# The next tile's gate sums of the mLSTM heads, spread over three chunks of VectorE's program

### What does this kernel compute?

```python
def mlstm_chunk(q, k, v, ig, logf, C0, n0, m0):
    b = jnp.cumsum(logf, axis=-1)                       # the gate sums
    D = jnp.where(causal, b[..., :, None] - b[..., None, :] + ig[..., None, :], -jnp.inf)
    inter = b + m0[..., None]
    m = jnp.maximum(jnp.max(D, axis=-1), inter)         # the maxima
    w_intra = jnp.exp(D - m[..., None])                 # the differences
    w_inter = jnp.exp(inter - m)
    s = jnp.einsum('bhtd,bhsd->bhts', q, k) * w_intra
    num = jnp.einsum('bhts,bhse->bhte', s, v) + w_inter[..., None] * jnp.einsum('bhed,bhtd->bhte', C0, q)
    den = jnp.sum(s, axis=-1) + w_inter * jnp.einsum('bhd,bhtd->bht', n0, q)
    h = num / jnp.maximum(jnp.abs(den), jnp.exp(-m))[..., None]
    ...
```

### What was edited?

`dve_gate_sums` keeps the scan (and, in the last tile, the samples' sums) and the copy of the carry. The sum of input gate and cumulated gate, the maxima, the running reference and the samples' maxima go into a new function, `dve_gate_maxima`; `dve_gate_rows` keeps the differences. For tile t + 1 they stand in VectorE's list after chunk s = 0, 1 and 2; before, the first function stood after s = 1 and the second after s = 2. Every operation stays, with its operands.

```diff
@@ dve_gate_sums
         dve.wait_ge(dve.done, dve.n)
-        v.tensor_copy(out=fcar[:], in_=R3[:, npr - 1:npr]).then_inc(dve.done, dve.tick())
-        v.tensor_tensor(out=R1[:, 0:n], in0=R1[:, 0:n], in1=R3[:, 0:n], op=ALU.add).then_inc(dve.done, dve.tick())
-        dve.wait_ge(dve.done, dve.n)
-        v.tensor_reduce(out=mx[:, 0:nck], in_=R1[:, 0:npr].rearrange("p (s t) -> p s t", t=w), axis=AX,
-                        op=ALU.max).then_inc(dve.done, dve.tick("mx", l, t))
-
-    def dve_gate_rows(l, t):
+        v.tensor_copy(out=fcar[:], in_=R3[:, npr - 1:npr]).then_inc(dve.done, dve.tick("fs", l, t))
+
+    def dve_gate_maxima(l, t):
...
+        dve.wait_ge(dve.done, dve.at("fs", l, t))
+        v.tensor_tensor(out=R1[:, 0:n], in0=R1[:, 0:n], in1=R3[:, 0:n], op=ALU.add).then_inc(dve.done, dve.tick())
+        dve.wait_ge(dve.done, dve.n)
+        v.tensor_reduce(out=mx[:, 0:nck], in_=R1[:, 0:npr].rearrange("p (s t) -> p s t", t=w), axis=AX,
+                        op=ALU.max).then_inc(dve.done, dve.tick("mx", l, t))
         dve.wait_ge(dve.done, dve.at("mx", l, t))
         v.tensor_tensor_scan(out=mref[:, m_at + 1:m_at + 1 + nck], data0=mx[:, 0:nck], data1=mx[:, 0:nck],
                              initial=mref[:, m_at:m_at + 1], op0=ALU.max, op1=ALU.max).then_inc(dve.done, dve.tick())
...
         dve.wait_ge(dve.done, dve.n)
+        dve.note("mref", l, t)
+
+    def dve_gate_rows(l, t):
...
+        dve.wait_ge(dve.done, dve.at("mref", l, t))
         v.tensor_tensor(out=dcr[:, 0:nck], in0=mref[:, m_at:m_at + nck], in1=mref[:, m_at + 1:m_at + 1 + nck],
                         op=ALU.subtract).then_inc(dve.done, dve.tick("dcr", l, t))
...
@@ dve_heads
         dve_gate_sums(l, 0)
+        dve_gate_maxima(l, 0)
         dve_gate_rows(l, 0)
...
                 for h in next_heads(t, s):
                     dve_k(l, t + 1, h)
+                if s == 0:
+                    dve_gate_sums(l, t + 1)
                 if s == 1:
-                    dve_gate_sums(l, t + 1)
+                    dve_gate_maxima(l, t + 1)
                 if s == 2:
                     dve_gate_rows(l, t + 1)
```

More of the change, by code:

```diff
@@ L1206, in dve_gate_rows @@
         m_at = 4 * t
-        pv = lambda Rt: Rt[:, 0:npr].rearrange("p (s t) -> p s t", t=w)
+        dve.wait_ge(dve.done, dve.at("fs", l, t))
[3 more added lines that the diff above has]
+                        op=ALU.max).then_inc(dve.done, dve.tick("mx", l, t))
         dve.wait_ge(dve.done, dve.at("mx", l, t))
@@ L1211, in dve_gate_rows @@
         if t == NTL - 1:
-            sv = lambda Rt: Rt[:, npr:n].rearrange("p (t b) -> p t b", b=NSQ)
             dve.wait_ge(d_m0.done, 16 * (l + 1))
@@ L1225, in dve_gate_rows @@
         dve.wait_ge(dve.done, dve.n)
+        dve.note("mref", l, t)
+    def dve_gate_rows(l, t):
+        v = dve.e
+        c0, n = TILES[t]
+        npr = min(n, TP - c0)
+        nck = 4 if t < NTL - 1 else 1
+        w = npr // nck
+        m_at = 4 * t
+        pv = lambda Rt: Rt[:, 0:npr].rearrange("p (s t) -> p s t", t=w)
+        dve.wait_ge(dve.done, dve.at("mref", l, t))
         v.tensor_tensor(out=dcr[:, 0:nck], in0=mref[:, m_at:m_at + nck], in1=mref[:, m_at + 1:m_at + 1 + nck],
@@ L1231, in dve_gate_rows @@
         if t == NTL - 1:
+            sv = lambda Rt: Rt[:, npr:n].rearrange("p (t b) -> p t b", b=NSQ)
             bs = mnx[:].unsqueeze(1).to_broadcast([H, NST, NSQ])
```

### Where does the old version spend its time?

How to read it: one execution, slowest core, us unless ns; L and a number is a source line. 1 busy time by engine, 2 the same in 40 slices (tenths; PEclk the granted TensorE clock), 3 DMA queues, 4 the chain that set the end, 5 groups by cost and what they waited for, 6 DMA issues and landing times.

```text
span 2936.9 us, 41053 instructions; the slowest of 8 cores (2921.9 to 2936.9 us)
## 1 busy us (share of the span) xinstructions
PE 2636.7 (90%) x14608; PEld 1252.2 (43%) x14608; DVE 1380.0 (47%) x2485; ACT 818.4 (28%) x1406; POOL 233.7 (8%) x386
## 2 busy tenths in 40 slices
PE   3999999898677799999999999998976769999997
PEld 1344444344333344444444444444442334444443
DVE  1344142656477524533253243255656872453426
ACT  2311101345367310110231111134536652011013
POOL 0000000033211100000000000001331110000000
PEclk8999999999888799999999999999988879999998
DMA  8132030200400522312212122120030014231203
GB/s 185 37 58 37 15 65 13 36 1 9 71 1 1 90 48 70 80 45 56 44 22 44 21 46 44 22 44 5 1 78 2 1 25 93 58 94 44 44 1 120
DMA packets 36598, 129.76 MB, mean 44 GB/s; under 512 B 8496, under 2 KB 8880, under 8 KB 28720
## 3 DMA queue, kind: packets, MB, share of 16 engines
q0 software_dynamic: 16640, 90.86, 17.3%
q1 hardware_dynamic: 19760, 36.27, 3.9%
HBM read 199.99 MB, written 17.98 MB: 74 GB/s over the span
## 4 chain that ended last, share of the span: by engine, by line
PE 77%; DVE 9%; ACT 5%; issue 5%; DMA 4%; POOL 1%; DVEq 0%; ACTq 0%; SPq 0%; POOLq 0%
PE ps L478 22%; PE ps L483 21%; PE ps L504 21%; PE ps L556 4%; PE ps L582 2%; DMA x<-xT 2%; DVE l_xc L1430 2%; DVE xn L1123 2%; PE ps L418 1%; DMA l_xes<-scv 1%; PE ps L705 1%; DMA ph<-l_php 1%; ACT l_tmp L1032 1%; ACT l_tmp L1037 1%; PE ps L522 1%
## 5 line engine op out<-in xcount | busy, mean ns | idle before, releaser
L478 PE MATMUL ps<-xn,r 128*128 128x512 bf16 (+1 forms) x3520 | 712.1, 346 | 18.1 <-DVE xn L1123 15.3
L483 PE MATMUL ps<-xn,r 128*128 128x512 bf16 (+1 forms) x3520 | 707.9, 345 | 0.0
L1146 DVE TENSOR_TENSOR f_h<-f_sg,ps 128x512 bf16<-128x512 f32 (+1 forms) x440 | 262.1, 598 | 942.8 <-PE ps L483 882.7
L504 PE MATMUL ps<-f_h,f_r 128*128 128x512 bf16 (+1 forms) x3520 | 638.9, 344 | 3.7 <-DVE f_h L1146 1.9
L834 ACT ACTIVATE f_sg<-ps 128x512 f32<-128x512 f32 (+1 forms) x440 | 230.5, 525 | 1474.1 <-PE ps L478 1357.4
L1162 DVE SCALAR_TENSOR_TENSOR x<-ps,x 128x512 f32<-128x512 f32 (+1 forms) x640 | 376.3, 600 | 243.3 <-PE ps L504 233.4
L478 PEld LDWEIGHTS ps<-xn,r 128*128 128x128 bf16 x3520 | 304.5, 99 | 355.4 <-issue 35.5
L483 PEld LDWEIGHTS ps<-xn,r 128*128 128x128 bf16 x3520 | 307.4, 99 | 335.8 <-issue 6.4
L504 PEld LDWEIGHTS ps<-f_h,f_r 128*128 128x128 bf16 x3520 | 302.1, 98 | 337.1 <-issue 4.7
L1123 DVE SCALAR_TENSOR_TENSOR xn<-x,vec,rs 128x512 bf16<-128x512 f32 (+1 forms) x240 | 145.7, 654 | 51.7 <-ACT rs L810 51.7
L556 PE MATMUL ps<-xn,r 128*128 128x512 bf16 (+1 forms) x640 | 135.4, 367 | 33.2 <-DVE h_vw L1270 17.1
(11 more groups left out here) (172 smaller groups left out, 1816.9 us busy)
## 6 DMA issues: line engine op xcount, KB each, us to landing
r<-wgu POOLq DMA_DIRECT2D x44, 1024.0 KB, 14.5
f_r<-wdn POOLq DMA_DIRECT2D x44, 512.0 KB, 8.1
x<-xT SPq DMA_DIRECT2D x4, 2048.0 KB, 17.2
r<-win POOLq DMA_DIRECT2D x8, 1024.0 KB, 15.2
s_F<-sCT SPq DMA_DIRECT2D x16, 512.0 KB, 7.3
oCT<-s_F SPq DMA_DIRECT2D x16, 512.0 KB, 2.8
yT<-x SPq DMA_DIRECT2D x4, 2048.0 KB, 7.8
r<-sCT POOLq DMA_DIRECT2D x4, 1024.0 KB, 14.3
```

Of the source, the lines that this page charges most:

```text
L478: i = pe.e.matmul(pg[:, 0:n], lhsT=wt[:, kc, jj * 128:(jj + 1) * 128], rhs=xn[:, kc, c0:c0 + n], start=(kc == 0), stop=(kc == NKC - 1))
L483: i = pe.e.matmul(pu[:, 0:n], lhsT=wt[:, kc, 256 + jj * 128:256 + (jj + 1) * 128], rhs=xn[:, kc, c0:c0 + n], start=(kc == 0), stop=(kc == ...
L504: i = pe.e.matmul(pt[:, 0:n], lhsT=wt[:, jl % 2, m * 128:(m + 1) * 128], rhs=hg[:, jl, c0:c0 + n], start=(jl == 0), stop=(jl == nj - 1))
L1146: dve.e.tensor_tensor(out=hg[:, jl, c0:c0 + n], in0=sg[u % 2][:, 0:n], in1=ps[(b0 + 2 * u + 1) % 7][:, 0:n], op=ALU.mult).then_inc(dve.don ...
```

### What were the times without the change?

| | |
|---|---|
| time, median of 3 | 2938.5 us (lowest 2937.88) |
| profiled execution | 2938.01 us; span of its slowest core 2936.9 us, of the others 2921.9 to 2934.8 |
| busy over the span | PE 90%, DVE 47%, ACT 28%, POOL 8% |
| 600 to 650 us (heads), busy of 50 us | PE 47.16, DVE 31.56, ACT 25.19, POOL 17.84; PEclk 0.97 |
| PEclk, 650 to 652 us | 1.00 |
| PEclk, 652 to 654 us (PE busy 0.02 us) | 1.00 |
| PEclk, 654 to 656 us | 0.62 |
| PEclk, 656 to 658 us | 0.53 |
| PEclk, 658 to 660 us | 1.00 |

### What happened to the run time?

About level: a run takes 0.38% less time than it did.

The kernel after took 2927.4 to 2929.8 us, its ratio to the kernel before is 0.9962 with a 95% interval of 0.9944 to 0.9979. Of 2938.5 us that is 11 us less (6 to 16). The profiled execution has cores of 2915.3 to 2928.7 us, against 2921.9 to 2936.9 before; the slowest core is now core 2.

What follows compares the result with a forecast made beforehand. TensorE, busiest in the heads stage, was held up by waits for VectorE's v product and the clock lost behind them. Six full tiles at -2.4 us (-14.5) and the last tile (-3) took 2938.5 to 2921 us, range 2911 to 2938.

Steps and rivals of the forecast that it cites:

- three short ones: TensorE's waits for the v product in each full tile: three under 1 us, which should leave the clock up.
- The strongest way to slower: New wait in a tile's first chunk drops the clock while the shortened one still does: +1.0 us per tile, 2944.5 us.
- The second wait: TensorE's 2.03 us wait behind the gate sums: VectorE's delay falls from 2.8 to about 1.6 us, wait to about 0.8.
- The clock: The 16 matmuls behind the 2.03 us wait take 5.30 us, not 3.61; keeping the clock up gives 1.7 us per tile.
- The new wait: Scan moved a chunk ahead starts some 0.8 us later, all taken as a new TensorE wait: +0.8 us per tile.
- The short last tile: TensorE's waits for h_hn, 4.7 us per layer: spreading the tile's chain gives back about 1.5 us per layer, -3 us.

### Why the prediction had the mechanism and over-sized the gain

The main cause of the measured 11 us (ratio 0.9962, interval 0.9944 to 0.9979) is that TensorE no longer waits 2.03 us for VectorE's v product in one chunk of each full tile, and so no longer loses clock behind that wait. Behind it 16 matmuls took 5.30 us at a granted clock of about 0.53 (the lower level, 1.2 GHz) in place of 3.61 us at 1.00. After, the longest such wait is 1.2 us, and the 16 matmuls take 3.61 us behind every one of the 144 waits. Most of what the full tiles gave back was clock: 1.7 us in each of the 40 of 48 tiles (three per layer, two layers, eight cores) where it had fallen, 8.5 us per core; shorter waits gave 0.9 us.

That it is the long wait, and not the slot or the place of the scan, was shown from both sides. With the whole block of sums moved one chunk earlier, the wait (2.0 to 2.5 us) and the slow matmuls moved along, the full tiles gained 0.2 us per layer, and the kernel 4 us, from the short last tile. With the new order kept and the maxima formed three times, the wait grew to 2.7 us and more, slow matmuls came back behind 21 of 48 waits, and the kernel was as slow as before (1.0004, interval 0.9992 to 1.0017).

Point by point, against the prediction. A full tile is four chunks of 128 columns; its waits for the v product stand in the second, third and fourth.

- That TensorE's waits for the v product cost time, and that the change would turn waits of 2.03 and 0.81 us per tile into three short ones that leave the clock up: right. Forecast were 0.8, 0.8 and 0.5 us; measured 0.71, 1.18 and 0.49 in the second and third tile. The strongest way to slower, in which the new wait drops the clock by itself, did not come about.
- The second wait was the first term that failed: it was to give back 1.2 us per tile and gave 0.9. The prediction had VectorE reach the mask 1.6 us after the copy of k; it was 1.94 us (644.95 to 646.89). The running reference, a scan of four columns of 0.21 us, now stands between the maxima and the mask: it starts when the maxima have ended, and the program then waits for it before the mask. Leaving it with the differences, as before, made the second wait 0.59 us, and that kernel was 14 us faster than before (0.9951, interval 0.9933 to 0.9969). Its interval overlaps that of the change, but both parts of its heads stages are shorter in the mean of 16: the 11 chunks that hold the full tiles' gate work (107.0 us for 107.7) and the end behind them (60.5 for 61.9). So the scan's move alone carries the whole gain in the full tiles, and moving the reference as well costs a little.
- The clock was the second term. The prediction charged 1.7 us to all six tiles of a core, from the one tile that it had read. The clock had fallen in 40 of 48 tiles, so its mean price was 1.4 us. Where it had stayed up, an instant at which the granted clock can change had cut the 2.03 us wait or stood at its start.
- The new wait was the third: charged at 0.8 us, it made the chunk in front of it 0.9 us longer in the second and third tile, and 1.4 us in the first, where it was 1.13 us long and not 0.71.
- Together: 2.4 us per tile were forecast, 14.5 us in all; the full tiles gave 4.7 us per layer, 9.4 us in all. The three terms were each some 0.8 to 0.9 us per layer too favourable, and these 5 us are the difference.
- The short last tile was forecast at 3 us in all and gave 3.3 (the end of the stage, 63.5 to 61.9 us per layer). Its own mechanism was there: TensorE's waits for h_hn fell from 3.9 to 2.4 us per layer in the mean of 16 stages, and undoing the new order for that tile alone cost 2.3 us per layer. But that the sum agreed is in part luck, since the clock moves these ends by more than the term. After the change nine of the 16 ends took 60.2 us, with 5 us at the lower clock, and seven took 63.3 to 64.9 us, with 12.6 to 14.4 us at it. In the kernel before all ends took 62.8 to 64.8 us; the 8 stages that had been spared one fall in their full tiles took 63.6 to 64.8, the other 8 took 62.8 to 63.0. With the full tiles in the new order and the last one in that of before, the ends had 12.2 us at the lower clock in place of 10.9 and took 0.7 us more in the mean than in the kernel before. So part of the clock that the full tiles gave back was taken again behind them. Which waits take it there was not tried.
- The start of the stage, where nothing was forecast, was 0.6 us longer in the mean (27.6 for 27.0). This too is clock: starts of about 26.2 us had 3.4 us at the lower level, those of 27.5 us and more 6.8 to 9.0 us, and after the change 13 of 16 were of the longer kind, before 8. Why was not tried.

Sum by parts of the stage: (-4.7 - 1.6 + 0.6) x 2 = -11.4 us, beside 11 measured and 17.5 forecast. The rest of the kernel, longer by 3.2 us in the profiled executions, is not explained.

One of the slow ends beside a fast one, in the kernel after, 710 to 720 us: first core 4 (end 60.2 us), then core 0 (64.5 us), with the columns stretch, length, busy us of PE, PEld, DVE, ACT and POOL, granted clock, DMA share, GB/s:

```profile
710.00:720.00 10.00, 8.22 (x86) 5.16 (x86) 6.93 (x23) 5.55 (x15) 4.04 (x5) 1.00 0.01 2
```

```profile
710.00:720.00 10.00, 8.36 (x80) 5.89 (x80) 5.93 (x18) 4.98 (x14) 3.79 (x6) 0.83 0.00 0
```

TensorE is as busy in both, but core 0 was granted 0.83 of the clock and got through fewer matmuls.

### What carries over to other kernels?

When a side task in one engine's list delays the busiest engine, price the wait and the clock behind it together, and cut the task where the longest wait becomes short. Moving work between waits that are already short brought nothing here, and cost 0.3 us per tile. A small dependent operation that the program waits for costs more than its own time: one of 0.21 us moved the operation behind it by 0.57 us. Read the price of the clock over all cores and tiles before it is multiplied, since one tile shows only that it can fall: whether a long wait costs clock depends on where it lies.

### What did the runs show of the hardware?

A wait of one length does not always cost clock. Behind waits of up to 1.2 us the clock never fell (0 of 624 in the six kernels). Behind 2.03 us it fell in 40 of 48 in the kernel before, behind 2.7 to 3.1 us, with the maxima formed three times, in 21 of 48. A longer wait did thus not make the fall more frequent; where the wait lay did. The granted clock changes at evenly spaced instants, which each of the 48 core records keeps from its start to its end to within 0.01 us. All 64 waits of 2.03 us behind which it fell lay whole between two of them; the other 16 were cut by one (13) or began within 0.05 us of one (3). Of the 2.7 to 3.1 us waits 47 of 48 were cut, and those cut towards their middle kept the clock. The clock could fall before the wait had ended: at 700.00 us in one from 697.73 to 700.46. The counts are therefore not odds for a wait of that length: they tell how the waits of one execution happened to lie.

On this the Trainium skill, page "TensorE: Matmul & The Clock Gate", section "What's actually happening", says that the chip's window of observation is free-running and does not start with the kernel's work, so that the moment of a change depends on where work falls in it. The traces agree: the instants are evenly spaced, and equal waits had different ends, within one core (2.73 us with 3.61 and with 5.06 us for 16 matmuls). No run moved a wait against the instants on purpose.

VectorE's operations on 4 partitions took as long as those on 128: 0.67 us for the add of 4x512 and 0.69 us for the mask of 128x512, in the same timeline of the kernel after.
